# Two token streams half a layer apart, with dynamic weight slots and transposed value sums

**Trace summary.** How to read it: one execution, slowest core, us unless ns; L and a number is a source line. 1 busy time by engine, 2 the same in 40 slices (tenths; PEclk the granted TensorE clock), 3 DMA queues, 4 the chain that set the end, 5 groups by cost and what they waited for, 6 DMA issues and landing times.

```text
span 2670.9 us, 37465 instructions; the slowest of 8 cores (2654.4 to 2670.9 us)
## 1 busy us (share of the span) xinstructions
PE 2343.6 (88%) x13818; PEld 1117.1 (42%) x13818; DVE 1125.4 (42%) x1644; ACT 1079.8 (40%) x1586; POOL 375.1 (14%) x407
## 2 busy tenths in 40 slices
PE   1777768999987788999997798999998779899999
PEld 0334333444443454444443343444444345344444
DVE  0434425444456324443454365544445522444443
ACT  2566514111266595121145576411126659522111
POOL 3111114000013102100012212200001210100000
PEclk9998879999999898999999898999999979999999
DMA  9356794346312205556533546555631220233334
GB/s 172 57 88 124 118 145 64 49 75 101 62 30 32 41 2 74 84 80 95 80 52 53 85 91 106 79 81 87 103 62 31 32 41 2 32 48 48 48 48 126
DMA packets 218706, 188.77 MB, mean 71 GB/s; under 512 B 65632, under 2 KB 208864, under 8 KB 218528
## 3 DMA queue, kind: packets, MB, share of 16 engines
q0 software_dynamic: 177136, 148.42, 37.8%
q1 hardware_dynamic: 41392, 37.96, 5.0%
HBM read 319.39 MB, written 11.67 MB: 124 GB/s over the span
## 4 chain that ended last, share of the span: by engine, by line
PE 72%; DMA 6%; ACT 6%; issue 4%; POOL 4%; DVE 4%; SPq 3%; DVEq 0%; POOLq 0%; ACTq 0%
PE psall L598 72%; ACT arena L622 4%; SPq L679 3%; POOL hT L672 2%; DMA WT<-ada_w 2%; DMA WT<-even_w_in 1%; DMA WT<-mlp_w 1%; DVE arena L633 1%; DVE ntmp L644 1%; ACT rstd L622 1%; PE psall L606 1%; POOL rtmp L633 1%; ACT hT L622 0%; DVE arena L644 0%; POOL arena L633 0%
## 5 line engine op out<-in xcount | busy, mean ns | idle before, releaser
L598 PE MATMUL psall<-hT,WT 128*128 128x512 bf16 x4656 | 1065.5, 387 | 58.1 <-POOL hT L672 23.0
L622 ACT ACTIVATE arena<-psall 128x512 f32<-128x512 f32 (+6 forms) x721 | 470.8, 662 | 1114.0 <-PE psall L598 1055.2
L598 PE MATMUL psall<-arena,WT 128*128 128x512 bf16 x3456 | 759.5, 381 | 3.6 <-DMA WT<-mlp_w 2.0
L598 PEld LDWEIGHTS psall<-hT,WT 128*128 128x128 bf16 x4656 | 458.3, 99 | 618.3 <-issue 108.9
L644 DVE SCALAR_TENSOR_TENSOR yT<-psall,mod,yT 128x512 f32<-128x512 f32 x480 | 359.7, 750 | 463.7 <-PE psall L598 463.5
L598 PEld LDWEIGHTS psall<-arena,WT 128*128 128x128 bf16 x3456 | 337.8, 98 | 412.5 <-issue 12.5
L644 DVE SCALAR_TENSOR_TENSOR arena<-psall,arena 128x512 bf16<-128x512 f32 x384 | 265.3, 691 | 385.4 <-ACT arena L622 385.2
L598 PE MATMUL psall<-arena 128*128 128x65 bf16 (+9 forms) x2872 | 324.9, 261 | 53.9 <-ACT arena L622 23.8
L598 PEld LDWEIGHTS psall<-arena 128*128 128x128 bf16 (+1 forms) x2872 | 183.0, 100 | 183.1 <-issue 98.7
L679 POOL DMA_DIRECT2D WT<-mlp_w x64 | 56.2, 878 | 1262.2 <-PE psall L598 1241.8
L622 ACT ACTIVATE arena<-psall,rk 128x1024 bf16<-128x1024 f32 (+1 forms) x224 | 188.8, 952 | 14.6 <-PE psall L598 14.3
(11 more groups left out here) (97 smaller groups left out, 952.5 us busy)
## 6 DMA issues: line engine op xcount, KB each, us to landing
WT<-mlp_w POOLq DMA_DIRECT2D x64, 1024.0 KB, 8.7
arena<-ada_w POOLq DMA_DIRECT2D x36, 1024.0 KB, 13.2
arena<-rpbx SPq DMA_DIRECT2D x64, 240.0 KB, 3.5
WT<-ada_w POOLq DMA_DIRECT2D x12, 1024.0 KB, 13.3
yT<-xT SPq DMA_DIRECT2D x3, 2048.0 KB, 25.9
WT<-even_w_in POOLq DMA_DIRECT2D x6, 1024.0 KB, 9.7
WT<-even_w_in POOLq DMA_DIRECT2D x24, 256.0 KB, 6.3
yT_out<-yT SPq DMA_DIRECT2D x6, 1024.0 KB, 4.2
```

The source lines that it names most:

```text
L598: h.matmul(R(out), lhsT=lhsT, rhs=rhs, start=start, stop=stop, skip_group_check=skip))
L622: return lambda h: h.activation(out=R(out), in_=R(in_), func=func, **kw)
```

**Old kernel.**

| what | value |
|---|---|
| time, median of 3 runs | 2676.01 us (2674.34 to 2677.42) |
| span of the profiled execution, slowest core | 2670.9 us (cores 2654.4 to 2670.9) |
| mean granted TensorE clock, by core | 0.951 to 0.956 |
| TensorE matmul busy | 2343.6 us, 88% |
| VectorE / ScalarE / GpSimd busy | 1125.4 / 1079.8 / 375.1 us |
| HBM read | 319.39 MB, 124 GB/s over the span |
| chain that ended last | PE 72%, DMA 6%, ACT 6%, issue 4%, POOL 4%, DVE 4% |

**Reference program.**

```python
for l in range(4):
    hp = modulate(yp, norm1_g[l], sh1p, sc1p)        # scales from ada_mod: s @ ada_w[l] + ada_b[l]
    hs = modulate(ys, norm1_g[l], sh1s, sc1s)
    if l % 2 == 0:    # gated width-3 conv || attention (sample: 2-D neighbourhood + 256 cached keys)
        mix = concat([a, attention(q, k, v)]) @ even_w_out[i]
    else:             # window-mean pooling || MLA attention (sample: 256 cached + 1024 keys), q_dim 96, v_dim 64
        mix = concat([pooled, dense_attn(q, k, v)]) @ odd_w_out[i]
    yp = yp + g1p * mix_p ;  ys = ys + g1s * mix_s
    yp = yp + g2p * (relu(modulate(yp, ...) @ w1[l])**2 @ w2[l])     # w1 1024 x 4096, w2 4096 x 1024
    ys = ys + g2s * (relu(modulate(ys, ...) @ w1[l])**2 @ w2[l])
```

**Change tried.** The rows become two groups, P (block 0) and S (blocks 1 and 2), each with its own attention, MLP, weight loads and part of the arena. The keys place the attention of S beside the MLP of P, then the MLP of S beside the next attention of P. Weight tiles become 1024 x 256, contiguous in HBM for each partition (reordered on the host, like the other inputs), in rings of slots (six for all but the MLP of S, which has four of its own) that the scheduler hands out as it does PSUM banks. Row blocks of 1024 scores are cut to 512. Sample rows of even layers are kept in the order of key blocks, so that the copies and DMAs that reordered k and v are gone. The odd layers' value sum has values and ones as the stationary operand (as the even layers had), and moves 512 columns of probabilities; RECIPROCAL and the transposes of the result give way to Ln, Exp and a multiplication. The rotary part of the keys is copied to the heads by VectorE in place of a DMA. Cut to its core:

```diff
+class Res:                      # a ring of slots or the PSUM banks; a Tl takes one when it is scheduled
+    def __init__(self, name, n, aps=None, join=None, owner=None):
+        self.free = [0.0] * n
+        self.users = [[] for _ in range(n)]
...
+    def place(self, spans):
+        groups = {}
+        for nd in self.nodes:
+            groups.setdefault(nd.grp, []).append(nd)
+        for g, lst in groups.items():
+            t0, t1 = spans[g]
+            lst.sort(key=lambda nd: (nd.key, nd.id))
+            pe = [nd.dur if nd.engs == ("pe",) else 0.0 for nd in lst]
+            tot = sum(pe) or 1.0
+            cum = 0.0
+            for n, (nd, w) in enumerate(zip(lst, pe)):
+                nd.key = t0 + (t1 - t0) * cum / tot + 1e-6 * n
+                cum += w
...
-        NW = 2
-        WT = [sb("WT%d" % i, (128, 8, 512), BF16) for i in range(NW)]
+        WC = slots("WC", 6, 2048, BF16, 8)
...
-        def wtile(srcs, key=None):
-            s = wt_i[0] % NW
-            bWT[s] = P.renew(bWT[s])
-            DMA("pool", [(WT[s][:, 0:src.shape[1], c0:c0 + nc_], src) for (c0, nc_, src) in srcs], [], [bWT[s]],
-                "wt%d" % s, key=key)
+        def wtile(res, src, ncol=256, key=None):
+            t = Tl(P, res, dt=BF16)
+            DMA("pool", [(t[:, :, 0:ncol], src.rearrange("p (k c) -> p k c", k=8))], [], [t.b], None, key=key)
+            return t
...
-        def mlp(l, with_ada):
+        def mlp(G, l, last):
+            WR = ar.ring(4, (128, 8, 256), BF16, "WB") if G.name == "S" else WC
...
-            for h in range(8):
-                acc = PT(P, 2, zone=[4])
-                for c in range(10):
-                    s_ = PT(P, 2, zone=[0, 2])
-                    ACT(p_[:], s_[:], AF.Exp, [s_.b, brk], [bp], scale=rk[:, vt, h:h + 1])
-                    MMG([(acc[:, (q // 4) * 512 + (q % 4) * 65:(q // 4) * 512 + (q % 4) * 65 + 65], p_[:, q * 128:(q + 1) * 128],
-                          Vx[:, vt, h, 0:65], c == 0 and q % 4 == 0, c == 9, True) for q in range(8)], [bp, bV[vt]], [acc.b])
-                normalise(acc, 2, 4, at, bat, h % 2)
-                if h % 2 == 1:
-                    head_pair_out(h // 2, at, bat, 8, 512, [1, 2])
+            for h in range(8):
+                accs = [bank(AC) for _ in range(2)]
+                for c in range(10):
+                    for u in range(2):
+                        s_ = bank(SC)
+                        ACT(p_[:], s_[:], AF.Exp, [s_.b, brk[c]], [p_.b], scale=rk[:, c, h:h + 1])
+                        MMG([(accs[u][:], vo(c, h), p_[:], c == 0, c == 9, True)], [p_.b, bV[c], bones], [accs[u].b])
+                for u in range(2):
+                    head_out(G, h, accs[u], accs[u].b, attT, u * 512, 512, batt[u][h // 2], key=25 + (h * 20 + 20 + u) * 0.03)
...
+        for l in range(depth):
+            group("aS%d" % l, attn, GS, l)
+            if l + 1 < depth:
+                group("adaA%d" % (l + 1), ada_part, l + 1, "A")
+            group("mP%d" % l, mlp, GP, l, l + 1 == depth)
+            group("mS%d" % l, mlp, GS, l, l + 1 == depth)
+            if l + 1 < depth:
+                group("adaB%d" % (l + 1), ada_part, l + 1, "B")
+                group("aP%d" % (l + 1), attn, GP, l + 1)
...
+            la = P.work("aS%d" % l) + P.work("mP%d" % l) + (75.0 if l == 0 else 0.0)
+            spans["aS%d" % l] = (t, t + la)
+            spans["mP%d" % l] = (max(t, 110.0), t + la)
+            spans["adaA%d" % (l + 1)] = (max(t, 110.0), t + 0.7 * la + 30)
+            t += la
+            lb = P.work("mS%d" % l) + (P.work("aP%d" % (l + 1)) if l + 1 < depth else 0.0)
+            spans["mS%d" % l] = (t, t + lb)
+            spans["aP%d" % (l + 1)] = (t, t + lb)
+            spans["adaB%d" % (l + 1)] = (t, t + 0.5 * lb)
+            t += lb
+        P.place(spans)
         P.schedule()
```

More of the change, by code:

```diff
@@ L131, in region @@
         out = self.bufs(n, name)
-        for x in out:
-            x.lw = sorted(prior)
+        if prior:
+            jn = self.join(prior)
+            for x in out:
+                x.lw = [jn.id]
         keep.append((lo, hi, out))
@@ L162, in add @@
                     nd.alloc = t
+                    if t.res.join is not None:
+                        deps.add(t.res.join)
                 t.users.append(nd.id)
@@ L166, in add @@
             nd.sem = sem
[L167 to L171, removed]
+            if sem is not None:
+                if sem in self.dlast:
+                    deps.add(self.dlast[sem])
+                self.dlast[sem] = nd.id
+                self.dcount[sem] = self.dcount.get(sem, 0) + 16 * len(fns)
+                nd.cnt = self.dcount[sem]
         deps.discard(nd.id)
@@ L183, with work @@
     LAT = {"pe": 0.22, "act": 0.12, "dve": 0.10, "pool": 0.12, "sp": 0.1}
-    DMA_RATE = 0.33e6
+    DMA_RATE = 0.34e6
+    LEAD = 12.0
+    def place(self, spans):
[11 more added lines that the diff above has]
+                cum += w
+    def work(self, grp):
+        return sum(nd.dur for nd in self.nodes if nd.grp == grp and nd.engs == ("pe",))
     def schedule(self):
@@ L209, in schedule @@
                     nd.np += 1
+        for lst in byres.values():
+            lst.sort(key=lambda nd: nd.key)
+            for a, b in zip(lst, lst[1:]):
+                gates.setdefault(a.id, []).append(b.id)
+                b.np += 1
+        self.gates = gates
         free = {e: 0.0 for e in self.ENG}
@@ L230, in avail, with released @@
             return best, bs
+        ndone = [0]
+        def released(s):
+            sn = nodes[s]
+            sn.np -= 1
+            if sn.np == 0:
+                if sn.kind == "join":
+                    sn.done = True
+                    ndone[0] += 1
+                    for s2 in sn.succ:
+                        if sn.ready > nodes[s2].ready:
+                            nodes[s2].ready = sn.ready
+                        released(s2)
+                    for s2 in gates.get(s, ()):
+                        released(s2)
+                else:
+                    for e2 in sn.engs:
+                        cand[e2].add(s)
+        for nd in nodes:
+            if nd.np == 0 and nd.kind != "join":
+                for e in nd.engs:
+                    cand[e].add(nd.id)
         total = len(nodes)
-        ndone = 0
-        while ndone < total:
+        while ndone[0] < total:
             pick = None
@@ L266, in schedule @@
                 for b in range(t.start, t.start + t.nb):
-                    nd.deps.update(bank_users[b])
-                    bank_free[b] = INF
+                    nd.deps.update(t.res.users[b])
+                    t.res.free[b] = INF
+                if nd.kind == "dma" and nd.sem is None:
+                    nd.sem = "%s%d" % (t.res.name, t.start)
+                    self.dcount[nd.sem] = self.dcount.get(nd.sem, 0) + 16 * len(nd.fns)
+                    nd.cnt = self.dcount[nd.sem]
             nd.eng, nd.done = e, True
@@ L299, in schedule @@
                     sn.ready = r
[L300 to L303, removed]
+                released(s)
             for s in gates.get(i, ()):
[L305 to L311, removed]
+                released(s)
+            ndone[0] += 1
+        self.est = max(nd.fin for nd in self.seq)
     def stuck(self, cand, ndone):
@@ L322, in stuck, with spread @@
             nxt = [(u, nodes[u].eng is None and nodes[u].np, nodes[u].key) for u in t.users if not nodes[u].done][:3]
-            msg.append("held banks %d+%d left %d next %s" % (t.start, t.nb, t.left, nxt))
+            msg.append("%s held %d+%d left %d next %s" % (t.res.name, t.start, t.nb, t.left, nxt))
         for e in self.ENG:
-            msg.append(e + " " + str([(i, nodes[i].key, nodes[i].alloc.zone if nodes[i].alloc else None) for i in sorted(cand[e])[:6]]))
+            msg.append(e + " " + str([(i, nodes[i].key, nodes[i].alloc and (nodes[i].alloc.res.name, nodes[i].alloc.zone))
+                                      for i in sorted(cand[e])[:6]]))
         raise RuntimeError("; ".join(msg))
+    def spread(self, jn):
+        if jn.reps is None:
+            last, todo, seen = {}, list(jn.deps), set()
+            while todo:
+                d = todo.pop()
+                if d in seen:
+                    continue
+                seen.add(d)
+                p = self.nodes[d]
+                if p.kind == "join":
+                    todo.extend(self.spread(p))
+                    continue
+                k, v = (("D", p.sem), p.cnt) if p.kind == "dma" else (("E", p.eng), p.pos)
+                if k not in last or v > last[k][0]:
+                    last[k] = (v, d)
+            jn.reps = [d for _, d in last.values()]
+        return jn.reps
     def emit(self):
@@ L344, in emit @@
                 need[("E", e)] = kn[("E", e)] = nd.pos - 1
-            for d in sorted(nd.deps, key=lambda d: -nodes[d].fin):
+            ds = set()
+            for d in nd.deps:
+                if nodes[d].kind == "join":
```

(233 more changed lines are left out.)

1310 lines of the change are left out of this document (574 added, 736 removed).

**After the run.** New time over old: 0.9511, so faster.

The changed kernel takes 2541.5 to 2548.4 us beside 2674.3 to 2677.4 us before: ratio 0.9511, 95% interval 0.9494 to 0.9529, so 4.9% faster, some 131 us. The forecast was 2470 us with a range of 2380 to 2590 us; the time lies in the range, and 75 us of the forecast gain did not come. Executions in which the cores of a die ran at a lower granted clock (one of the changed kernel, 2929 us with one die at 0.81) are left out of all times.

The account below looks back on a forecast made before the run. TensorE was taken to set the time in the MLP stretches and to wait on small work around attention elsewhere. 2676 - 180 (idle) - 35 (clock) + 15 (value sums) = 2476 us; predicted 2470 us, range 2380 to 2590.

Parts of the forecast that it names:

- The main cause: Around attention, where TensorE waits on small work: one stream's MLP matmuls fill the other's attention, 180 us less.
- The price of the value sums: Odd layers' value sums on TensorE: 72.8 us plus about 9 us of transposes become about 80 to 106 us; 15 us added.
- The idle that was to be filled: TensorE's 276 us idle after the start: two thirds filled, 180 us; the start itself stays.
- The double loads: Cast queue: each stream loads its own weights, roughly 93 MB more, some 1640 us of engine time, below the span; nothing added.
- The clock: Three attention stretches at granted clock 0.88 or 0.89, holding 548 us of matmul: nearer full clock, 35 us less.
- The strongest way to a slower kernel: Fixed order: GpSimd, issuing twice the weight loads, holds back norm and rotary work; near 2740 us, chance of slower 0.15.

**Why the prediction was right in direction and too large in size.**

**The main cause holds.** The forecast said that one stream's MLP matmuls would fill the other's attention. With the two streams' keys put back in step (the prompt's attention, then the sample's, then both MLPs), and the double weight loads, slots, contiguous tiles and new value sums all kept, the kernel took 2676 to 2682 us, the time of before (ratio 1.0001); out of step it takes 2545 us. So the 4.9% come from the order of the two streams; what else the change does comes to zero in sum when measured in step, within the half per cent of that interval. That sum hides two opposite parts: in step TensorE idles 273 us, 54 less than before, and is busy 63 us more. The order itself takes off 79 us of idle (273 to 195) and 56 us of busy time, about half of the latter by a higher granted clock. Of the other parts only the value sums and some of the loads were taken back alone; what the slots, the contiguous tiles and the dropped reordering are worth each stays open, and so does how much another order in step would have kept: one was tried.

**The price of the value sums was set too low.** The odd layers' value sums went from many matmuls of 65 columns to fewer of 512, and the forecast added 15 us for that. Put back alone, the old sums save 39 us (2503 to 2507 us): 27 us of TensorE's busy time and 12 us of idle. The forecast compared a group's 72.8 us busy with up to 106 us; but 65-column matmuls started 29 to 32 ns apart, so 1408 of them take an estimated 42 us, and the rest of the 72.8 us is time that the score matmuls between them used too. The right sum is worked out from starts: 0.12 us for four of 65 columns against 0.22 us for one of 512, 32 us over 320 rounds, less 8.5 us for 96 transposes, plus an estimated 3 us for the prompt, near the 27 us of busy time measured. The Trainium skill, page "TensorE: Matmul & The Clock Gate", section "Back-to-back issue gap", gives a gap of N / 2.4 + 2.5 ns for an isolated matmul at full clock; an estimate from it is 29.6 ns for 65 columns and 215.8 ns for 512. The trace agrees with it (29 to 32 and 218 to 219 ns), in streams where each matmul has its own weight load. For such streams the same section expects another spacing, about 131 ns at 512 columns, and there the trace does not agree: 218 to 219 ns.

**The idle that was to be filled was set too large.** This is the largest miss. The forecast expected 180 us of the 276 us of idle after the start to be filled; 126 us were (276 to 150 us), and 133 of 327 over the whole span. The new order fills nothing in the first 490 us: from 60 us on TensorE idles 56 us there, and 45 us with the streams in step. With three quarters of the modulation loads left out the kernel took 2470 to 2483 us, some 70 us less, and the wait for their tiles fell from 55.5 to 16.2 us. These loads are not new (TensorE waited 36.6 us for them before), but they now share six slots with the loads of two streams, on DMA engines that are 0.89 busy in layer 0. Which of these it is, or their place in the order, was not told apart.

**The double loads were not free.** The forecast added nothing for 93 MB more. Leaving out 96 of the prompt's 128 MLP loads, 50 MB, saved 26 us, 19 of them idle; this also frees slots and GpSimd's time. The DMA engines' time was forecast as 1640 us and is 58.6% of 2545, 1491 us, below the span as forecast. So a price of nothing does not follow from a queue that has time left; which waits the extra loads lengthen was not isolated.

**The clock came back, but less than forecast.** The forecast took 35 us off. The stretches at the lower of TensorE's two clock levels (1.2 GHz) shrank from 252 to 160 us, with TensorE busy in 158 and 115 us of them. Matmuls of 512 columns start 427 ns apart there for 216 ns at 2.4 GHz, so about half of that busy time is lost, an estimated 79 and 58 us: 21 us came back. Busy time none the less rose by 7 us, and the value sums are the reason. Columns moved, summed over all matmuls, are 5148896 before, the same with the old value sums put back, and 5225312 in the changed kernel: 76416 more, an estimated 32 us at 2.4 GHz. So 32 us more for the sums and 21 us less by the clock leave some 11 us, near the 7 us measured.

With these sizes the forecast's own sum is 2676 - 133 - 21 + 32 = 2554 us, near the 2545 us measured; of the 78 us between it and 2476 us, 47 are idle that was not filled, 17 the value sums and 14 the clock.

**The strongest way to a slower kernel did not come.** It was that GpSimd, which issues twice the weight loads at 0.88 us each, would hold back its other work. GpSimd has 709 operations for 407, the loads' issues among them, but an MLP load now takes it 0.54 us; its busy time is 428 us for 375, and TensorE's waits for its work in the arena went from 41.0 to 4.1 us.

**What to carry to other kernels.**

Two independent streams half a stage apart can fill a matmul engine's waits: here the order alone was worth some 130 us of 2676, as idle time, as clock, and as short delays that the busy time hides. Look where it does so: nothing was gained in the first 490 us. Price a matmul by the distance between starts, not by its group's busy time, where groups alternate. Before swapping operands so that a matmul moves more columns, multiply columns by count: the old sums, in 1120 more but narrower matmuls, moved 76416 fewer columns and made the kernel 39 us faster. When every stream loads its own weights, look for the loads that an in-order engine meets one by one, with little work behind each: with 96 of the prompt's MLP loads left out and the DMA engines at 0.68 in layer 0 instead of 0.89, the wait for the modulation weights was still 46.5 us, for 55.5.

**What was not expected of the hardware.**

A matmul of 65 columns with a weight load of its own of 128 columns started every 29 to 32 ns at full clock, so that four of them cost 0.12 us: the loads, 96 to 99 ns each in their rows, started as close together and overlapped one another. And a wait costs more than its idle time: between the kernel in step and the kernel out of step lie 79 us of idle and 56 us of busy time for the same 13082 matmuls, at mean granted clocks of 0.955 and 0.969 on the cores shown; an estimated 28 of the 56 us are the clock.
